# Low half of the second weight piece used last in a norm's first chunk; gate rows copied ahead of a conversion; GpSimd makes one low half in four parts in two attentions

## What was changed

Three edits. In a norm's first chunk the products with the low half of the second piece come last, for both tiles, and VectorE makes that low half after it has split the four groups. In the two mixers with gates, ScalarE copies the gate rows before it converts the next piece, not after. In FOX and REL, GpSimd makes the low half of the second `w_out` piece in four parts of 512 columns, one after each of pairs 2 to 5; VectorE no longer makes it.

```diff
@@ gpsimd: weigh
+                piece = [s["piece"] for s in steps if s["kind"] == "mix" and s["mixer"] == m][0] + 1
+                raw_piece, hi_piece, lo_piece = (v[piece % RING] for v in (raw, w_hi, w_lo))
                 for u in range(PAIRS[m]):
...
                     ins.then_inc(prob_normed, 1)
+                    if 2 <= u < 6:
+                        part = slice(512 * (u - 2), 512 * (u - 1))
+                        pool.wait_ge(hi_made, piece + 1)
+                        pool.wait_ge(lo_made, piece)
+                        ins = nc.gpsimd.tensor_tensor(lo_piece[:, part], raw_piece[:, part],
+                                                      hi_piece[:, part].bitcast(F32), ALU.subtract)
+                        if u == 5:
+                            ins.then_inc(lo_made, 1)
@@ scalar: proj
                     nc.scalar.copy(z_rows, ps[:, Z_BANK, 0:S]).then_inc(z_rows_made, 1)
+                    hi_upto(last + RING)
                     act.wait_ge(gates_made, GATES[m] + 2)
...
-                if steps[steps.index(s) + 1]["kind"] == "proj":
+                if after["kind"] == "proj" and after["form"] != "gates":
                     hi_upto(last + RING)
@@ vector: norms
                 both(0, 1)
+                lo_upto(p)
                 turn(s, 0)
-                lo_upto(p + 1)
+                both(1, 0)
                 turn(s, 1)
-                both(1, 0)
                 both(1, 1)
                 turn(s, 2, 3)
                 lo_upto(p + RING - 1)
@@ vector: mix
-                        if k == 2:
-                            lo_upto(p + 1)
...
                     values_lo(m, U - 1)
+                    dve.wait_ge(lo_made, p + 2)
+                    lo_skip(p + 2)
                     lo_upto(p + RING - 1)
@@ tensor: first_product (blocks(t, half, part, low) is four matmuls; part 1 is the low half of xt)
+                for t in range(T):
+                    pe.wait_ge(xt_hi_made, turn_at + 2 * t + 1)
+                    pe.wait_ge(hi_made, p + 1)
+                    blocks(t, 0, 0, start=True)
+                    turn(pre, 2 * t + 1)
+                    split(p)
+                    blocks(t, 0, 0, low=True)
+                    pe.wait_ge(xt_lo_made, turn_at + 2 * t + 1)
+                    ins = blocks(t, 0, 1)
+                    if t == 1:
+                        ins.then_inc(piece_used, 1)
+                    pe.wait_ge(xt_hi_made, turn_at + 2 * t + 2)
+                    pe.wait_ge(hi_made, p + 2)
+                    blocks(t, 1, 0)
                     if t == 0:
                         if pre["to_swa"]:
                             conv_weights(1)
                         turn(pre, 2)
+                    pe.wait_ge(xt_lo_made, turn_at + 2 * t + 2)
+                    blocks(t, 1, 1)
+                split(p + 1)
+                for t in range(T):
+                    ins = blocks(t, 1, 0, low=True, stop=True)
+                    if t == 0 and tile0:
                         ins.then_inc(gu_tile0, 1)
+                ins.then_inc(piece_used, 1)
```

More of the change, by code:

```diff
@@ L1774, in first_product, with blocks @@
                 turn_at = 4 * s["after_turn"]
[L1775 to L1786, removed]
-                    if t == 0:
[L1788 to L1795, removed]
+                def blocks(t, half, part, low=False, start=False, stop=False):
+                    w = (w_lo if low else w_hi)[(p + half) % RING]
+                    for k in range(4):
+                        ins = nc.tensor.matmul(ps[:, banks[t], :], x_blocks(4 * half + k, t)[part],
+                                               w[:, 512 * k:512 * (k + 1)], start=start and k == 0,
+                                               stop=stop and k == 3)
+                    return ins
+                for t in range(T):
[12 more added lines that the diff above has]
+                    blocks(t, 1, 0)
+                    if t == 0:
                         if pre["to_swa"]:
```

## The computation

```python
h = (silu(rmsnorm(x, g) @ wg) * (rmsnorm(x, g) @ wu)) @ wd        # six of these
z = rmsnorm(x, g) @ w_in                                          # mixers: q, k, v and, for two, gates
p = softmax(q @ k.T / sqrt(64) + bias, causal)                    # FOX and REL: 16 heads, in 8 pairs
y = (p @ v) @ w_out                                               # w_out: 4 pieces of 128x2048
```

## Where the time went without the edit

| what | value |
|---|---|
| time, median of 3 runs | 1624.45 us (1624.03 to 1624.7) |
| profiled execution: its own time / its span | 1622.91 / 1621.2 us |
| TensorE busy, matmuls | 1568.9 us (97%) |
| VectorE busy | 1036.0 us (64%) |
| ScalarE busy | 798.3 us (49%) |
| GpSimd busy | 78.5 us (5%) |
| mean granted TensorE clock | 0.997 |
| chain that ended last | PE 89%, DVE 5%, ACT 2%, issue, DMA and POOL 1% each |

### One profiled run, no edit

One profiled execution on the slowest core, in us unless ns is written; L12 is line 12 of the kernel. 1 busy time (PEld: TensorE's weight loads), 2 busy tenths in 40 slices (PEclk: granted clock), 3 DMA queues, 4 the chain that ended last, 5 costly groups with the idle time before them and its releaser, 6 DMA issues.

```text
span 1621.2 us, 24311 instructions
## 1 busy us (share of the span) xinstructions
PE 1568.9 (97%) x9500; PEld 1359.8 (84%) x9500; DVE 1036.0 (64%) x1171; ACT 798.3 (49%) x959; POOL 78.5 (5%) x118
## 2 busy tenths in 40 slices
PE   6999999999999999999899999989999999899998
PEld 6888887788888888888688888878888889688887
DVE  6566686656657666765565667666666665665665
ACT  5444555744446444554454445545444453444443
POOL 7000010000000000001100000000000000200000
PEclk9999999999999999999999999999999999999999
DMA  7656555465665565563365564536665655155652
GB/s 256 204 181 207 176 157 149 130 207 182 189 200 184 181 205 181 180 205 109 104 219 186 181 205 145 182 131 207 194 195 181 207 196 169 48 187 182 205 176 86
DMA packets 198150, 286.50 MB, mean 177 GB/s; under 512 B 9169, under 2 KB 149520, under 8 KB 198080
## 3 DMA queue, kind: packets, MB, share of 16 engines
q1 hardware_dynamic: 193488, 271.09, 51.3%
q0 software_dynamic: 4448, 13.91, 2.9%
q10 hardware_dynamic: 144, 0.52, 0.1%
HBM read 282.86 MB, written 1.05 MB: 175 GB/s over the span
## 4 chain that ended last, share of the span: by engine, by line
PE 89%; DVE 5%; ACT 2%; issue 1%; DMA 1%; POOL 1%; DVEq 0%; ACTq 0%; POOLq 0%
PE ps L1715 42%; PE ps L1837 22%; PE ps L1844 11%; PE ps L1705 5%; PE ps L1782 3%; DVE w_lo L1122 2%; PE ps L1735 1%; ACT w_hi L726 1%; PE ps L2069 1%; PE ps L2122 1%; DMA mx<-xn 1%; PE ps L2025 1%; PE ps L2149 1%; DVE xt L1181 1%; DMA gain<-in_norm_g_dram 1%
## 5 line engine op out<-in xcount | busy, mean ns | idle before, releaser
L1122 DVE TENSOR_TENSOR w_lo<-raw,w_hi 128x2048 fp32r<-128x2048 f32 x257 | 588.7, 2295 | 336.0 <-ACT w_hi L726 336.0
L726 ACT CAST w_hi<-raw 128x2048 fp32r<-128x2048 f32 x257 | 488.6, 1905 | 101.6 <-PE ps L1715 47.3
L1837 PE MATMUL ps<-xt,w_hi 128*128 128x512 f32 x1536 | 365.1, 390 | 0.0
L1837 PEld LDWEIGHTS ps<-xt,w_hi 128*128 128x128 f32 x1536 | 285.3, 188 | 57.2
L1715 PE MATMUL ps<-xt,w_hi 128*128 128x256 f32 x1472 | 208.9, 284 | 2.4 <-DVE w_lo L1122 2.4
L1844 PEld LDWEIGHTS ps<-xt,w_lo 128*128 128x128 f32 x1536 | 196.9, 191 | 7.5
L1844 PE MATMUL ps<-xt,w_lo 128*128 128x256 f32 x1536 | 199.2, 283 | 0.0
L1715 PEld LDWEIGHTS ps<-xt,w_hi 128*128 128x128 f32 x1472 | 190.4, 192 | 6.3 <-DVE w_lo L1122 5.1
L1715 PE MATMUL ps<-w_hi,ht_hi 128*128 128x512 f32 x528 | 163.4, 391 | 0.0
L1715 PE MATMUL ps<-w_hi,ht_lo 128*128 128x512 f32 x528 | 163.0, 390 | 0.0
L1715 PE MATMUL ps<-w_lo,ht_hi 128*128 128x512 f32 x528 | 162.8, 389 | 0.0
(11 more groups left out here) (243 smaller groups left out, 1405.3 us busy)
## 6 DMA issues: line engine op xcount, KB each, us to landing
raw<-in_ffn_w_gate_dram SPq DMA_DIRECT2D x132, 512.0 KB, 4.0
raw<-in_ffn_w_up_dram SPq DMA_DIRECT2D x132, 512.0 KB, 5.0
raw<-in_ffn_w_down_dram SPq DMA_DIRECT2D x132, 512.0 KB, 4.2
raw<-in_fox_w_in_dram SPq DMA_DIRECT2D x24, 512.0 KB, 4.3
raw<-in_a_w_in_dram SPq DMA_DIRECT2D x24, 512.0 KB, 4.5
raw<-in_w_kv_dram SPq DMA_DIRECT2D x16, 512.0 KB, 5.0
raw<-in_ab_w_in_dram SPq DMA_DIRECT2D x14, 512.0 KB, 4.7
gain<-in_norm_g_dram POOLq DMA_DIRECT2D x12, 512.0 KB, 4.1
```

The costliest lines, as they stand in the source:

```text
L726: nc.scalar.copy(w_hi[slot][:, :], raw[slot][:, :]).then_inc(hi_made, 1)
L1122: nc.vector.tensor_tensor(w_lo[slot][:, :], raw[slot][:, :], w_hi[slot][:, :].bitcast(F32), ALU.subtract).then_inc(lo_made, 1)
L1837: nc.tensor.matmul(ps[:, GU_LOOP + b, :], w_hi[slot][:, col[b]], xt[:, kb, :], start=kb == 0, stop=False)
```

## A guess before measuring

TensorE, busy for 97% of the span, was taken to bound the kernel nearly everywhere, so only removing its waits counts. 1624.45 - 7 (attentions) - 2 (norms), gate rows 0, gave 1615.4 us, range 1611.5 to 1620.0 us.

## Timing with the edit

New time over old: 0.9942, so faster.

| | before | after |
|---|---|---|
| time, median of 6 runs | 1624.14 us (1623.71 to 1624.7) | 1614.38 us (1612.0 to 1617.32) |
| profiled execution: its own time / its span | 1622.91 / 1621.2 us | 1614.66 / 1612.9 us |
| FOX: from the scores of pair 2 to the first output product | 24.67 us | 21.10 us |
| REL: the same stretch | 23.61 us | 20.42 us |
| chunk behind the third SwiGLU's norm: first product to the next chunk's | 14.21 us | 13.12 us |

The ratio after/before is 0.9942 (95% interval 0.9932 to 0.9952), 9.4 us less.

The account below looks back on a forecast made before the run.

Parts of the forecast that it names:

- The attention term: FOX and REL loops: taking the low half off VectorE gives back 3.5 us in each, 7 us in all.
- The clock inside that term: FOX pair loop: 3.5 us come back, 2.6 us of pace and about 0.9 us of matmuls slow as at a lower clock.
- GpSimd's price: Attention loops: a 128x512 part costs GpSimd about 1.04 us, so a pair takes it 2.7 us.
- FOX's pace: Attention loops: pairs' scores begin 3.3 us apart, and GpSimd's 2.7 us a pair fits into that.
- The norm term: Norms: TensorE's waits for the second tile's normed half go, later low halves cost some back; net 2 us gained.
- The five waits of 4.2 us: Norms: TensorE's waits for the second tile's normed half, 4.2 us in five places, go as VectorE makes it 2.3 us earlier.
- the new waits at the late low half: Norms: TensorE, arriving sooner, waits for two low halves at VectorE's end, 0.4 us in five norms, 0.2 in the others.
- The gate rows: Gate rows' copy on ScalarE: it moves, but TensorE has no wait there, so 0 us.

## Afterwards

### Why the total came out as predicted, though several of its steps did not

The main cause of the 9.4 us is the attention edit: with it alone the kernel took 1617.5 us against 1624.05, 6.5 us less by the ratio. The other two edits together, without it, gave 3.9 us (ratio 0.9976). The two sum to 10.4 us where the whole change gave 9.4; the difference is within the intervals. That the predicted 1615.4 us lies so near the measured 1614.38 us is in part luck, as the last point says.

- **The attention term: 7 us predicted, 6.5 measured; mechanism right.** VectorE's low half of 2.7 us stood in the loop that passes from scores through maxima, reciprocals and GpSimd back to TensorE. With it gone the stretch from the third pair's scores to the output products fell by 3.57 us in FOX (the forgetting attention) and 3.19 us in REL (the relative-position attention), where 3.5 each was said. Making the same half on VectorE in one piece during pair 6, while TensorE had 5.6 us of other products, gave the same time (1613.27 us): the engine did not matter, the place did.
- **The clock inside that term: sum right, split wrong.** The prediction took 3.5 us apart into 2.6 us of pace and 0.9 us of slow matmuls behind it. The clock in FOX was at 1.2 GHz for 3.4 us, 1.7 us of lost clock, and it fell already inside the stretch counted as pace: the products with the values took 1.55 us there, at full clock 0.88. So some 0.7 us of the 2.6 was the clock's too. Each of the four profiled kernels with VectorE's piece in the loop shows such a stretch in both attentions, none of the four without it does.
- **GpSimd's price: 1.04 us a part predicted, 1.27 measured.** The price of a multiply with one broadcast input was taken for a subtract of two full tiles. The Trainium skill, GPSIMD Engine Reference, "3.1 Elementwise — side-by-side cycle accounting", gives about 2.6 cycles an element for a two-input elementwise operation, against 1 for VectorE. From that and the 1.2 GHz that the page has for GpSimd, an estimate for 512 elements is 1.1 us plus the dispatch; the trace has 1.27 us. A pair then costs GpSimd 2.9 us and not 2.7. In FOX that fitted into the pace of 3.2 to 3.3 us. In REL, to which the prediction gave FOX's pace, pairs come 3.03 us apart and GpSimd idles only 0.18 us of it; with the low half made by VectorE in one piece in the loop's tail the loop was 0.33 us shorter. With each part made twice pairs came 4.03 us apart.
- **The norm term: 2 us predicted, and this step failed in its size.** The five waits of 4.2 us for the second tile's normed half went, as said. But the new waits at the late low half, put at 0.4 us in five norms and 0.2 in the others, did not come in the five, and in three others only 0.1 us each was lost: TensorE's waits for low halves in the following chunks fell from 3.0 us to 0.6, with the norms' edit alone too, since VectorE lost its idle gaps and made the two halves back to back. The two traces read 5.1 us gained at the norms, less 0.3 us lost, with the gate rows' edit in.
- **The gate rows: "TensorE has no wait there: 0". This step failed.** It is true of the kernel before: with the gate rows' edit alone the time was 1623.77 against 1623.84 us. It is false of the kernel with the norms' edit, which makes a low half later, so frees a ring slot later, so lands a load later. ScalarE then waited 2.62 us for the load with the gate rows behind it, and TensorE 1.43 us and 0.40 us for the rows, the first with 3.4 us of half clock behind it. The norms' edit alone brought only 1.5 us (ratio 0.9991, 0.9981 to 1.0001); with the gate rows ahead of the conversion it came to 3.9 us.
- **What the prediction left out and what hid its misses.** It had no term for low-clock stretches in other stages. The profiled execution after had them in two places where the one before had none, and they took back 3.2 us of the 11.9 that the stages gave. A norm term too small by 2.8 us made up for most of that, and that the two nearly cancel is luck.

### What to carry to other kernels

Price an instruction by its place in a loop of engines, not by its engine's busy share: 2.7 us on an engine that is 64% busy cost 3.2 to 3.6 us in a loop with the clock behind it, and nothing that the times show in a gap of the loop's tail. When an edit moves the step that frees a buffer, follow the load that waits for the buffer to everything queued behind its first reader; a small reordering that is worth 0 alone can be worth 2 us or more beside it. In these traces waits of 1.4 to 2.7 us on TensorE were followed by 3.4 us at half clock in some places and not in others, so such a bubble can cost more than its length.

### What the runs showed of the hardware

**The length of a wait alone does not tell whether the clock falls.** Waits of 1.97 us (window attention) and 2.38 us (after the mLSTM) are in all eight traces at the same length; the clock fell at the first in six and behind the second in two. The bubbles of 2.13 and 2.71 us in the attentions had it behind them in all four traces that have them. Waits of 2.37 and 2.38 us in the same loops, with GpSimd's parts made twice, had not. In that kernel the clock also fell with no wait of over 0.15 us in the 8 us before it: at 209.9 us, behind twenty small transposes, and stayed at 1.2 GHz for 3.4 us.

```profile
207.60 2.39 PE L1769 MATMUL ps<-ident,qs 8*128 8x8 f32 x20
209.93 1.12 PE L1748 MATMUL ps<-ident,xn 128*128 128x128 f32 x4
```

What decides is not shown here.

**What a slow stretch costs depends on the place.** The one just shown put TensorE back by 1.5 us. In the window attention a stretch of 3.4 us cost 0.3 us in each of the four traces that have one, and the one of 6.8 us in the kernel after cost 1.6 us. The spread of the runs of the kernel after goes with the granted clock: 1612.0 us at a mean of 0.998, 1617.32 us at 0.995. A stretch of 3.4 us at half clock lowers the mean by 0.001 and costs up to 1.7 us, so 0.003 is three of them, up to 5.1 us, where the runs differ by 5.3. Runs of the kernel before at 0.994 took 1624.2 to 1624.5 us and those at 0.996 took 1622.1 to 1624.8 us, so there a stretch cost less.

**GpSimd held VectorE up.** Before, VectorE's low half took 2.75 and 2.66 us in the loops against a median of 2.29 us elsewhere, each time begun while GpSimd's multiply was running. The timeline of the kernel before; the FOX multiply, then REL's multiply and low half:

```profile
767.32 1.61 POOL L625 TENSOR_TENSOR shared<-shared,rmass 128x256 f32<-128x256 f32 x2 [1.72 <-DVE rmass L1616]
...
1386.15 1.61 POOL L625 TENSOR_TENSOR shared<-shared,rmass 128x256 f32<-128x256 f32 x2 [1.13 <-DVE rmass L1616]
...
1387.25 2.66 DVE L1122 TENSOR_TENSOR w_lo<-raw,w_hi 128x2048 fp32r<-128x2048 f32 x1
```

Both times the low half ended 2.15 us after the multiply did (768.93 to 771.08 and 1387.76 to 1389.91), while GpSimd's 1.61 us were the same as ever. The 2.15 us stand in all eight such places of the four traces that have this low half in the loops. The Trainium skill, SBUF — State Buffer, "Who interferes with whom", says that a VectorE instruction with two SBUF inputs contends with a GpSimd instruction that reads SBUF, and that the shared port pair is an exclusive lock. The trace agrees with that in that the later one is held up and in the constant rest; no run here isolates it. In the kernel after the part of GpSimd took 1.27 or 1.28 us in each of its eight places, beside VectorE's reads of PSUM.
